# Eight-part hybrid trunk step on one core: paired first tiles, column-wise norm sums and roots, a folded long convolution, and moved modulation units

## The edit

Six edits, in one diff:

1. `two_products`: in A, out and f1_0 the first two tiles run side by side, chunk by chunk, as the chunks become ready. `late_product` (f2) does the chunks but the last two of both first tiles, waits, then finishes tile 0 and tile 1.
2. Norm sums are by token column: for each chunk 5 matmuls with the squares as weights and one column of ones, placed between the tiles of out and of the last f2 as the squares come; two chunks are left for the end.
3. The root and reciprocal are of 128x5; PE spreads them to all partitions with 5 matmuls (`rms_spread`) into PSUM, from where DVE scales. ACT's table for the root is loaded earlier.
4. The convolution of 512 is folded around its middle: DVE forms sums and differences, spectra take 2 chunks instead of 4 (and 3 one-row matmuls for the edge), the inverse 256 columns instead of 512; ACT scales the halves, DVE unfolds.
5. Attention in layer 0 streams "wwmmwwmm": two modulation units run after F1, two after F3; T1 goes through banks G0 and G1.
6. Delta's reciprocals are in pieces of 192 columns, put between a step's two DVE parts, the rest after step 3. In mix, the merged tiles are rounded in pairs and the low parts of the first four made before the last pair.

```diff
-("attn", H, "wwwwmmmm" if layer < DEPTH - 1 else "wwww")
+("attn", H, "wwmmwwmm" if layer < DEPTH - 1 else "wwww")
...
+def two_products(phase, layer, step, acts, ready):
+    chains = []
+    for t in range(2):
+        w = parts(phase, t, layer, step)
+        _, fl_b = fill(phase, f"t{t}_b", layer, step)
+        _, fl_a = fill(phase, f"t{t}_a", layer, step)
+        chains.append((w, over_banks[t], fl_a, fl_b))
+    for k in range(KC):
+        pe.wait_ge(ready[0], ready[1] + (k + 1))
+        for w, tile, fl_a, fl_b in chains:
+            by_parts(tile[:, 0:HALF], w, 0, acts, 0, HALF, KC, fl_a, ks=(k,))
+            m = by_parts(tile[:, HALF:NT], w, 0, acts, HALF, NT, KC, fl_b, ks=(k,))
+            if k == KC - 1:
+                m.then_inc(unit_used, 1)
...
 def late_product(phase, layer, step, n, ready):
-    w = parts(phase, 0, layer, step)
...
+    for t in range(2):
+        w = parts(phase, t, layer, step)
...
+        for ap, a, b, fl in (...):
+            by_parts(ap, w, 0, act_f, a, b, n, fl, ks=range(n - 2))
     pe.wait_ge(act_ready, ready)
-    for ap, a, b, fl in halves:
-        m = by_parts(ap, w, 0, act_f, a, b, n, ks=range(n - 2, n))
-    m.then_inc(unit_used, 1)
+    for w, tile in chains:
+        for ap, a, b in (...):
+            m = by_parts(ap, w, 0, act_f, a, b, n, ks=range(n - 2, n))
+        m.then_inc(unit_used, 1)
...
+def sum_squares(phase, layer, ks):
+    for k in ks:
+        pe.wait_ge(sq_ready.sem, ...)
+        for c in range(NCH):
+            m = pe.matmul(ap[:, c:c + 1], hv[:, k, c * P:(c + 1) * P], ones[:, 0:1], ...)
+def rms_spread(phase, layer):
+    for c in range(4):
+        m = pe.matmul(ap[:, c * P:(c + 1) * P], rmsc[:, c:c + 1].to_broadcast([P, P]), ident, ...)
+    pe.matmul(ap[:, 0:P], rmsc[:, 4:5].to_broadcast([P, P]), ident, ...)
...
-sum_squares("norm2", L, hv, KC, sq_ready)
+for i in range(2):
+    products("out", L, i, h_b, ready=... if i == 0 else None,
+             after=lambda n: sum_squares("norm2", L, (n - 2,)))
+sum_squares("norm2", L, range(6, KC)); rms_spread("norm2", L)
...
 late_product(f"f2_{g}", L, i, n, ...)
-for t in range(1, 4):
+if last and i:
+    sum_squares("norm1", L + 1, (2, 3))
+for t in range(2, 4):
     one_product(f"f2_{g}", t, L, i, act_f, n)
+    if last:
+        sum_squares("norm1", L + 1, (4 * i + t - 2,))
...
+if qb == 1 and L < DEPTH - 1:
+    mod_units("attn", (0, 1), L, hd)
...
-    mod_units("attn", (0, 1, 2, 3), L, hd)
+    mod_units("attn", (2, 3), L, hd)
...
 def spectra(phase, prefix, by_token, table):
     for i in range(6):
-        for c in range(4):
+        for c in range(2):
+            row = 2 * (i // 3) + c
...
+        if table == 0 and i < 3:
+            m = pe.matmul(ap, edge[:, i * P:(i + 1) * P], by_token[0:1, 2, :], ...)
...
+for c in range(2):                                   # DVE, before the filter's spectra
+    for part, op in ((0, ALU.add), (2, ALU.subtract)):
+        tt(folded[:, part + c, :], tok[:, c, :], tok[:, 2 + c, :], op)
+nc.vector.tensor_copy(folded[0:1, 2, :], tok[0:1, 2, :])
...
+    tt(PA[:, 8 + j, 0:HALF_S], late, early, ALU.add)        # per signal tile j
+    tt(PA[:, 8 + j, HALF_S:NS], late, early, ALU.subtract)
...
+    nc.scalar.activation(yparts[:, j % 2, :], ap, ACT.Copy, scale=hyn[:, 0, j:j + 1])   # ACT
-    stt(g_, ap, hyn[:, 0, j:j + 1], g_, ALU.mult, ALU.add)
+    tt(unfolded[:, HALF_S:NS], even, odd, ALU.add)
+    tt(unfolded[:, 0:HALF_S], mirrored(even), mirrored(odd), ALU.subtract)
+    tt(g_, g_, unfolded, ALU.add)
...
+if step == 0 and hd < H - 1:                         # DVE, delta, before the o tiles
+    dve.wait_ge(rq_ready.sem, ...)
+if hd < H - 1:
+    inverse_norms(step * 192, 192)
...
+if step == 3 and hd < H - 1:
+    inverse_norms(4 * 192, 2 * NT - 4 * 192)
...
+if b == 2 and (half, s) == (1, 0):                   # DVE, mix
+    merged_low(range(4))
...
+merged_low(range(4, KC))
```

More of the change, by code:

```diff
@@ L49, in stream @@
 def stream(layer):
[L52 removed]
+    return [("A", 3, "wwww"), ("Z", 1, "wwww"), ("delta", H, "wmm" * 4), ("attn", H, "wwmmwwmm" if layer < DEPTH - 1 else "wwww"),
             ("C", 3, "wwww"), ("G", 1, "wwww"), ("mix", 3, "wwww"), ("out", 2, "wwww"),
@@ new lines, in late_product @@
+            def late_product(phase, layer, step, n, ready):
+                chains = []
+                for t in range(2):
+                    w = parts(phase, t, layer, step)
+                    _, fl_b = fill(phase, f"t{t}_b", layer, step)
+                    _, fl_a = fill(phase, f"t{t}_a", layer, step)
+                    tile = over_banks[t]
+                    for ap, a, b, fl in ((tile[:, 0:HALF], 0, HALF, fl_a), (tile[:, HALF:NT], HALF, NT, fl_b)):
+                        by_parts(ap, w, 0, act_f, a, b, n, fl, ks=range(n - 2))
+                    chains.append((w, tile))
@@ L794, in modulation, with products @@
+            def products(phase, layer, step, acts, chunks=KC, ready=None, after=None):
+                if ready is not None:
+                    two_products(phase, layer, step, acts, ready)
+                for t in range(0 if ready is None else 2, 4):
+                    one_product(phase, t, layer, step, acts, chunks)
+                    if after is not None:
+                        after(4 * step + t)
             def modulation(quarter, units):
@@ L1320, in shift_round @@
                     m.then_inc(ready.sem, 1)
+            table(ACT.Sqrt)
             act.wait_ge(x_in, 16)
@@ L1769, in low @@
                         m.then_inc(done.sem, 1)
+                    rms_read(f"norm{i + 1}", layer)
                     for k in range(KC):
@@ L1779, in scale_split @@
                     low(KC - 1)
+                    rms_left(f"norm{i + 1}", layer)
                 def last_shifts():
@@ L1987, in _ @@
                                      pr("b_mod")[:, bass.ds(hd * 8 + 16, 4)])
-                        for part in () if hd == H - 1 else ((0,), (1,), (2,), (3,))[step]:
-                            quarter = cut(sc, 1926 + part * (NT // 2), NT // 2)
-                            nc.vector.reciprocal(quarter, quarter)
+                        if step == 3 and hd < H - 1:
+                            inverse_norms(4 * 192, 2 * NT - 4 * 192)
                         dve.drain()
```

244 lines of the change are left out of this document (149 added, 95 removed).

## The computation

```python
hmix = rmsnorm(x, norm1_g) * (1 + sc1) + sh1           # sc, sh, g: cond @ w_mod + b_mod
q_a,k_a,v_a,beta,alpha,z_a, q_b,k_b,v_b, u_c, gates = split(hmix @ w_in)
o_a = gated_deltanet(...)      # conv, l2norm of q and k, chunked recurrence, 4 heads
o_b = differential_attention(...)                      # 4 heads, softmax pairs
h = filter(n); h = h / sum(abs(h))                     # hyena: long convolution
y = irfft(rfft(v*x1, 2n) * rfft(h, 2n))[n/2 : n/2+n] + v*x1*d
x = x + g1 * ((sig(g_a)*(o_a@w_a) + sig(g_b)*(o_b@w_b) + sig(g_c)*(o_c@w_c)) @ w_out)
hffn = rmsnorm(x, norm2_g) * (1 + sc2) + sh2
x = x + g2 * ((silu(gate) * up) @ w_ffn_out)           # gate, up = split(hffn @ w_ffn_in)
```

## The kernel as it stood

| | us |
|---|---|
| median of three runs | 3333.83 (3331.43 to 3337.35) |
| the profiled execution | 3329.95 |
| its span | 3328.2 |
| mean granted TensorE clock | 0.969 of full |
| PE busy | 3065.1 (92%) |
| DVE, ACT, POOL busy | 1370.9, 777.5, 1444.9 |

### One profiled run, no edit

The page is one execution under the profiler, slowest core; times in us unless marked ns, Lnnn a source line. Parts: engine busy times, 40 slices in busy tenths (PEclk is TensorE's granted clock), DMA queues, the critical chain, the costliest instruction groups (busy, mean ns, idle before and its releaser), DMA issues.

```text
span 3328.2 us, 54294 instructions
## 1 busy us (share of the span) xinstructions
PE 3065.1 (92%) x20594; PEld 2807.2 (84%) x20594; DVE 1370.9 (41%) x2192; ACT 777.5 (23%) x1599; POOL 1444.9 (43%) x1106
## 2 busy tenths in 40 slices
PE   6998989888899989999989998899999998999997
PEld 5988888666886979999979888887789597999996
DVE  5066665443534432111241666754555453121113
ACT  2233332333122121010122333323422211100001
POOL 2475555321431535444434755543334053444443
PEclk8999999999999989999989999999999999999998
DMA  5212222332322412222232222223223141222221
GB/s 214 70 59 93 70 70 88 116 103 77 100 87 94 143 51 76 73 72 76 78 107 70 66 93 70 70 88 115 82 84 101 59 165 51 70 76 71 75 76 70
DMA packets 79680, 288.48 MB, mean 87 GB/s; under 512 B 8320, under 2 KB 8320, under 8 KB 77312
## 3 DMA queue, kind: packets, MB, share of 16 engines
q1 hardware_dynamic: 77616, 274.17, 25.4%
q10 hardware_dynamic: 1584, 10.67, 0.9%
q0 software_dynamic: 288, 1.05, 0.1%
HBM read 254.92 MB, written 30.93 MB: 86 GB/s over the span
## 4 chain that ended last, share of the span: by engine, by line
PE 76%; DVE 11%; issue 3%; DVEq 3%; POOLq 2%; DMA 2%; ACT 1%; POOL 1%; ACTq 0%; SPq 0%
PE ps_G L731 35%; PE ps_GPM L731 23%; PE ps_GPM L804 2%; PE ps_M L1173 2%; PE ps_M L955 2%; DVE outs L1812 1%; DMA ring<-in_W 1%; DVE outs L1935 1%; POOLq L2333 1%; DVE small L2037 1%; PE ps_M L1103 1%; PE ps_M L971 1%; PE ps_M L829 1%; PE ps_M L1080 1%; PE ps_M L1201 1%
## 5 line engine op out<-in xcount | busy, mean ns | idle before, releaser
L2265 POOL CAST w_hi<-ring 128x1024 fp32r<-128x1024 f32 x304 | 325.3, 1070 | 1640.5 <-PE ps_G L731 676.0
L2267 POOL TENSOR_TENSOR w_lo<-ring,w_hi 128x1024 fp32r<-128x1024 f32 x304 | 754.5, 2482 | 45.4 <-issue 1.6
L731 PE MATMUL ps_G<-x_hi,w_hi 128*128 128x320 f32 x1728 | 567.4, 328 | 51.5 <-DVE h_lo L1767 25.6
L731 PE MATMUL ps_G<-x_hi,w_lo 128*128 128x320 f32 x1728 | 544.9, 315 | 0.0
L731 PE MATMUL ps_G<-h_lo,w_hi 128*128 128x320 f32 x1600 | 505.7, 316 | 0.0
L731 PEld LDWEIGHTS ps_G<-x_hi,w_hi 128*128 128x128 f32 x1728 | 335.3, 194 | 69.2 <-POOLq L2268 27.7
L731 PE MATMUL ps_G<-room_o,w_hi 128*128 128x320 f32 x1248 | 332.0, 317 | 24.7 <-DVE room_o L1767 20.6
L731 PEld LDWEIGHTS ps_G<-x_hi,w_lo 128*128 128x128 f32 x1728 | 334.7, 194 | 0.0
L731 PE MATMUL ps_GPM<-room_o,w_hi 128*128 128x320 f32 x1248 | 323.0, 309 | 0.0
L731 PEld LDWEIGHTS ps_G<-h_lo,w_hi 128*128 128x128 f32 x1600 | 311.6, 195 | 1.9 <-issue 1.9
L731 PEld LDWEIGHTS ps_G<-room_o,w_hi 128*128 128x128 f32 x1248 | 224.4, 192 | 30.7 <-issue 17.0
(11 more groups left out here) (403 smaller groups left out, 5770.8 us busy)
## 6 DMA issues: line engine op xcount, KB each, us to landing
ring<-in_W SPq DMA_DIRECT2D x384, 512.0 KB, 3.6
big<-projected_tiles SPq DMA_DIRECT2D x12, 1280.0 KB, 7.0
projected_tiles<-big SPq DMA_DIRECT2D x40, 320.0 KB, 4.4
projected_tiles<-outs SPq DMA_DIRECT2D x32, 320.0 KB, 4.4
big<-in_MODS SPq DMA_DIRECT2D x4, 2048.0 KB, 22.1
big<-projected_tiles SPq DMA_DIRECT2D x18, 320.0 KB, 5.2
x<-in_X SPq DMA_DIRECT2D x2, 2560.0 KB, 10.1
big<-in_INV ACTq DMA_DIRECT2D x2, 1664.0 KB, 6.6
```

The lines of the kernel that those rows point to most:

```text
L731: m = pe.matmul(ap, w[wi][:, k, n0:n0 + width], acts[ai][k][:, a:b], start=(k == 0 and i == 0), stop=(k == chunks - 1 and i == 2))
L2265: nc.gpsimd.tensor_copy(hi, raw)
L2267: nc.gpsimd.tensor_tensor(wlo[:, slot * UNIT:(slot + 1) * UNIT], raw, hi.bitcast(F32), ALU.subtract)
```

## Forecast, written ahead of the run

PE, busy 92% of the span, was taken as the bound. Terms -35 convolution, -46 attention, -15 delta, -26.5 norm, A and f1_0, +8 out, +36 f2 sum to -78.5 from 3330.0; forecast 3255 us, range 3216 to 3290.

## On the chip

The kernel now needs 2.4% less time.

The changed kernel takes 3254.19 us in the median of four runs (3251.33 to 3255.01), the kernel before 3334.52 beside it: a ratio of 0.9758, 95% interval 0.9741 to 0.9775. Forecast were 3255 and a range of 3216 to 3290. The profiled execution after takes 3254.38 us, its span 3252.6, against 3328.2 before: 75.6 us less in the span, where the sum said 78.5.

A forecast was written before the change was run, and what follows sets the result against it.

The forecast's parts named there:

- Convolution: Both layers' folded convolution: less PE work, DVE's products set the pace, mix 17.5 us earlier per layer, -35 us.
- The third unit's split: Third tile of A, out, f1_0 and f2 steps: PE waits for POOL's split, 3.1 us (2.25 in f2).
- and I add 1.6 us of slow clock: Behind PE's waits for the third tile's weight split, a low clock costs another 1.6 us each.
- starts 4.2 us earlier without the long reciprocal: A of layer 0: start 4.2 us earlier, and 3.2 us won in the pair, together -7.4 us.
- 3.3 us as before: A of layer 1: from DVE's first scale to PE's first matmul takes 3.3 us, unchanged.
- Attention: Layer 0: slots refilled half a head ahead remove load and split stalls, -46 us; layer 1 priced at 0.
- Delta: Smaller reciprocal pieces shorten PE's waits for DVE in delta's steps: -15 us for six heads.
- (b): Rival: PE's waits for the third unit's split don't lower the clock, 3229 us; chance 0.24.
- (a): The forecast itself, with slow clock behind the waits: 3255 us, with bounds about 3222 to 3290; chance 0.58.
- (c): Rival: POOL is early, so the wait for the third unit's split never arises, about 3184 us; chance 0.06.
- (d): Rival: layer 0's attention stalls stay, as later loaded units meet an equally long wait, 3301 us; chance 0.07.
- (e): Rival: slower, POOL bounds every pair start; 3346 us at 9 us per start; chance 0.05.

The follow-up runs named there:

- Two runs: Each against the changed kernel: norm sums with 64 columns of ones, 3245.53 us; second tile of A, out and f1_0 pairs four chunks behind, 3221.05 us.
- the last kernel: Changed kernel plus pairs' second tile four chunks behind, f2's second tile later, attention's fourth split later, 64-column sums, early fold: 3171.76 us.
- the fourth split's run: Changed kernel, with POOL splitting each attention head's fourth unit only after DVE combined the second query block: 3251.02 us, ratio 0.9742.
- the undoing: Changed kernel, with delta's reciprocals back to four quarters of 320 columns at the end of each step: 3276.42 us, ratio 0.9835.

## Afterwards

### Why the prediction was right, and where it was not

- **Convolution: right, by its steps.** The fold is uncovered (3.79 us of idle time; "some 4"), the pairs set the pace (4.06), mix comes 17.3 and 17.8 us earlier in its layers (17.5).
- **The third unit's split: right in place, short by half in what follows.** The waits came where the text put them: 2.9 to 3.1 us at A, out and f1_0 (3.1 forecast), 2.23 us in f2 (2.25). What failed is the step "and I add 1.6 us of slow clock": the stretches below show 1.00 behind f2_0's wait, and no tile behind the eight waits of f2_0 and f2_1 was slow. The prediction named that itself as a sign of being wrong ("if the clock stays at 1.00 behind it"); its time came right only because A of layer 0 and attention cost what this step had priced too high.
- **A of layer 0: wrong, the step "starts 4.2 us earlier without the long reciprocal".** It started 7.35 us later. The sums took 14.76 us at a granted clock of 0.59 where the step took each record at 0.113 us, a figure read from a place that ran at full clock; and the pair's second tile asked for a bank that DVE's queue frees late. Two runs lifted one each, by 5.4 and 6.0 us, and together they gave 8.7.
- **A of layer 1: the term "3.3 us as before" failed.** From the first scale to PE's first matmul it took 6.3 us (1649.84 to 1656.12), so A started 12.7 us behind the residual, not 8.8. ACT's first rounding waits there for the DMA that saves x (`x_kept`), and DVE's low part for ACT; before, the slower norm had covered that transfer (ACT before, then ACT and DVE after):

```profile
1713.09 1.92 ACT L1318 ACTIVATE x_hi<-h,modc 128x512 fp32r<-128x512 f32 x4 [6.04 <-DVE h L1773]
```

```profile
1653.92 1.92 ACT L1402 ACTIVATE x_hi<-h,modc 128x512 fp32r<-128x512 f32 x4 [7.05 <-DMA x_kept<-x]
```

```profile
1654.96 1.01 DVE L1867 SCALAR_TENSOR_TENSOR h_lo<-h,modc,x_hi 128x512 fp32r<-128x512 f32 x2 [3.21 <-ACT x_hi L1402]
```

What followed was as priced, 19.4 us to the third tile for 16.6 and a wait of 3.1, and no slow tile came behind that wait. No run moves the save, so what it is worth isn't shown; the last kernel still has the wait, 7.0 us long.

- **Attention: right mechanism, mis-sized.** Of the missing 5.7 us in layer 0 the fourth split's run gave back 3.8; it was a collision that no row of before showed. In layer 1, priced at nothing, it gave back 1.4 of the 3.2.
- **Delta: mis-sized on the safe side**, 18 us by the traces and 22 to 26 by the undoing, for 15: the longest wait of delta's steps is 0.6 us.
- **Rivals.** (b), no slow clock, is what f2_0 and f2_1 did; with A of layer 0 and attention as priced the time would have been near 3235, between (a) and (b). (c), (d) and (e) did not occur.

Stretches after of 6 us behind POOL's waits (columns as above): behind 2.93 and 2.92 us at out and f1_0, 2.23 in f2_0, 2.06 in f2_2, and 3.06 at A of layer 1:

```profile
1091.00:1097.00 6.00, 5.97 (x32) 5.97 (x33) 0.00 (x0) 0.00 (x0) 3.41 (x2) 0.76 0.14 51
1169.50:1175.50 6.00, 6.00 (x32) 6.00 (x33) 0.00 (x0) 0.00 (x0) 3.41 (x2) 0.76 0.12 46
1285.90:1291.90 6.00, 5.98 (x41) 6.00 (x42) 0.00 (x0) 0.00 (x0) 3.44 (x2) 1.00 0.19 64
...
1602.40:1608.40 6.00, 5.94 (x30) 5.94 (x31) 0.00 (x0) 0.10 (x1) 3.40 (x2) 0.72 0.82 331
1675.40:1681.40 6.00, 5.92 (x40) 5.93 (x41) 5.77 (x4) 0.00 (x0) 4.05 (x2) 1.00 0.08 32
```

All eight waits of 2.23 us are followed by tiles of 48 matmuls in 7.27 us, none of them slow; the two of 2.06 us by 36 in 7.07 where 5.5 is usual; at A, out and f1_0 five of six tiles are 1.3 to 1.5 us slow. So some 10 us were lost where 26 were priced. Nor is it the same place each time: with f2's second tile later, the tile behind the same 2.92 us at f1_0 of layer 1 took 7.32 us (8.59 after), and the one behind 2.93 at out 10.07 (8.58); with out's first tile alone, one of the eight tiles behind 2.23 us took 8.80. A wait of 2 to 3 us need not cost clock, and its length alone does not tell which does; what does is left open.

### What to carry to other kernels

When tiles run side by side on two weight slots, let the second tile end well behind the first, and ask for its weights and its bank only where it starts: a pair that ends together takes away the cover of the next split. Price a short operation at the clock of the place where it will stand, and look at what else holds its bank, on whose queue. Before a wait on DVE is explained by DVE's queue, compare the operation's own duration with its usual one, beside what POOL does then.

### What the runs showed that was not expected

- The same 80 records of sums took 14.76 us at a granted clock of 0.59 with one column and 9.12 us at 1.00 with 64. PE and its weight loads are busy all the time in both.
- A DVE operation of 0.55 us took 1.56 beside POOL's subtraction.
- The same code in the same place differs between executions: layer 1's G with its convolution takes 92.7 us after and 95.9 with 64 columns, where nothing in it was changed. So a single phase of a single execution can mislead by 3 us as well: a gain counts only with the wait that went.
- A faster norm uncovered a transfer, the save of x, that no view of before had as a wait.
